# Where a weighed cache line is transposed and summed in a decoder step: one attention unit after its weighing, or two

## The chip, the cores and the metric

The kernel runs on one core of one Trainium2 chip. The metric is the device time of one execution in microseconds (us), lower is better. A difference of under 0.5% is treated here as no change.

## What is computed

The reference is one layer of a decoder step: 1024 prompt tokens and, beside them, 8 single new tokens, each with a past of 4096 tokens in a paged cache. The part that matters here is two attentions that share a stretch of the kernel.

For the prompt, each of the 8 heads attends over compressed blocks (all heads in one go), over selected blocks and over a window:

```
s = einsum('bsgrd,bkgd->bsgrk', q, k) * SCALE + bias
p = masked_softmax(s, mask)
o = einsum('bsgrk,bkgd->bsgrd', p, v)
```

For the 8 new tokens, the past rows of the cache are first compressed, 32 rows to a block, with one weight for each row and channel:

```
past_c = pool_c[layer, page_table].reshape(DB, past_len, 2, N_KV, HEAD_DIM)
summ   = einsum('bnlcgd,cld->bncgd', blk(past_c), cmp_pos)
blocks = einsum('bncgd,cde->bncge', summ, cmp_proj)
```

The kernel reads the 8 x 4096 past rows as 32 "lines" n = 0 to 31: each is 128 blocks by 8 rows of 256 numbers (1 MB, gathered by page number), and four lines make up one sequence. `summ` needs each line multiplied by its weights, the 8 rows of each block added up, and the result with blocks along the free axis.

## The kernel before, in words

**Attention units.** The prompt's attention is a list of 136 units a (`attention_units`): for each of 8 query tiles of 128 tokens (tile 0 to 7) one unit for the compressed branch, then for each head one for the selected branch (tile i has 128(i+1) columns) and one for the window (at most 640 columns). A unit passes through four steps, each engine being programmed by a loop over a that runs them with fixed lags:

- TensorE (`PE`), at its step a: the scores SC(a); the transposes TR(a-2) of the probabilities of unit a-2; the product PV(a-3) with the values; then whatever `BETWEEN` lists for a.
- VectorE (`DVE`), at its step a: adds the bias to SC(a) and takes the maximum (L2279, the window's first part L2275); then `add_line`, if one is due; then adds PV(a-3) into the output (L2308); then weighs a line (`weigh_line`), if one is due.
- ScalarE (`ACT`), at its step a, in this order: the exponential of unit a (it needs the DVE's maximum), then the copy of TR(a-2) out of PSUM, which PE's PV(a-2) needs.

Each engine runs its own list in order.

**Lines.** `LINE_AT` puts line n at unit a = 2 + 3n: units 2, 5, ..., 95, in tiles 0 to 5. At the end of its step a the DVE multiplies the whole gathered line by its weights (`weigh_line`, a 128x2048 multiplication, L1846). PE then transposes the 16 blocks of 128x128 with accumulation, which adds up the 8 rows (key `sT`, `add_tr`, L683; 16 matmuls). The DVE adds the 128x256 result to `summ` (`add_line`; L2166 for the first line of a sequence, a tensor_tensor of L1846 with 128x256 after that). Before the change PE does `sT` at the end of its step a+1 and the DVE adds at its step a+2.

**PSUM.** There are four slots of two banks; every result takes the next slot in the order that `psum_plan` writes down, and PE waits until the result four places earlier has been read out (`open_`, `read_out`). `sT` is one of the results in this order, so where it stands also sets which older result each of its neighbours waits for. With no `sT` near by, SC(a) waits for PV(a-5) to be read, TR(a-2) for SC(a-1) to be read by the DVE, and PV(a-3) for the copy of TR(a-3), which it needs anyway.

**Gathers.** The lines come into three buffers (`gring[n % 3]`). POOL's queue (`past_line`, L1323) issues the gather of line n+1 when `sT` of line n-2 has released the buffer; at each new row group (n = 8, 16, 24) it also loads new weights `posB` (L1337, two transfers), after the weighing of line n-1, and the weighing of line n waits for them. The SP queue takes no part in this stretch.

**Lines of the trace.** Helpers record all operations under their own line: L675 is any matmul (SC as `kL,qS` and `kH,qS`; PV as `A 128x64`), L679 the transposes TR, L683 `sT`, L1434 any activation, L1846 any tensor_tensor of the DVE.

Of the kernel before, what the change touches and what calls it, by code (L numbers as in the profile page):

```python
# [75 lines left out]
def token_tile(i):  # L76

    return (i * P, P) if i < NT else (T, DB)
# [15 lines left out]

SUMS_AT = 2
LINE_AT = {SUMS_AT + 3 * n: n for n in range(4 * DB)}
BETWEEN = {a + 1: [("sT", n)] for a, n in LINE_AT.items()}
BETWEEN.update({SUMS_AT + 3 * 4 * DB + 1 + 2 * b: [("sP", b)] for b in range(DB)})
BETWEEN.update({122: ["sc"], 124: ["sps", "scT"], 127: ["sov", "ix1"], 130: ["ix2"]})

# [42 lines left out]
def psum_plan():  # L143
# [17 lines left out]
    for a in range(n + AHEAD + 1):  # L161
# [4 lines left out]
        if a > AHEAD:  # L166
            order.append(("PV", a - AHEAD - 1))
        order += BETWEEN.get(a, [])
    order += [("glu", m, c) for m in range(2) for c in range(2)]
# [27 lines left out]
def hymba_step(nc, x_prompt, x_sample, cache_kv_cmp, cache_kv_sel, cache_kv_win, state_ssm_re, state_ssm_im,  # L197
# [8 lines left out]
    with ctx:  # L206
# [196 lines left out]
        def slot(key):  # L403
            s = U[key] % 4
            return PS[:, 2 * s:2 * s + 2, :].rearrange("p a b -> p (a b)")
# [108 lines left out]
        def full(eng, key):  # L514

            eng.wait_ge(filled, U[key] + 1)

        def read_out(eng, key):

            eng.wait_ge(emptied[U[key] % 4], U[key] // 4 + 1)  # L520

        def free(ins, key):

            ins.then_inc(emptied[U[key] % 4], 1)
# [55 lines left out]

        split = [(("wo", m), first_wo + m) for m in range(8)] + [(item, first_ffn + n) for n, item in enumerate(ffn)]
        split_number = {n: i for i, (_, n) in enumerate(split)}
        NWO = 8

# [14 lines left out]
        def _(sp):  # L599
# [17 lines left out]
            def past_parameters():  # L617
# [10 lines left out]
                for c in range(2):  # L628
                    for h in range(2):
                        sp.dma_start(pblk[64 * h:64 * h + 64, c, 64 * h:64 * h + 64], cmp_proj[0, c]).then_inc(pos_in, 16)  # L630

            for it, (src, kt, _) in enumerate(stream):
                if it == 2:
                    state_parameters()
# [30 lines left out]
        def _(pe):  # L665
# [249 lines left out]
            for a in range(n_at + AHEAD + 1):  # L915
# [37 lines left out]
                if t >= 0:  # L953
# [14 lines left out]
                    ins.then_inc(filled, 1)  # L968
                for key in BETWEEN.get(a, []):
                    compressed_branch(key)  # L970
# [458 lines left out]
        def _(act):  # L1429
# [3 lines left out]
            def f(out, in_, func=ACT.Copy, **kw):  # L1433
                return a_.activation(out, in_, func, **kw)  # L1434
# [143 lines left out]
            def compressed_branch(key):  # L1578
                if key[0] == "sP":
                    b = key[1]  # L1580
                    full(act, key)
                    own.step(f(kcTs[:, b], slot(key)[:, 0:P]))
                    free(f(vcs[:, b], slot(key)[:, P:2 * P]), key)
                elif key == "sps":
                    softmax_rows(1, pw_raw, pw_exp, Pc[0:64], 64)
                elif key == "scT":
                    full(act, key)
                    free(f(PcT, slot(key)[:, 0:64]), key)
                elif key == "sov":
                    full(act, key)  # L1590
                    free(f(osT[:, 0], slot(key)[:, 0:64]), key)
                elif key == "ix1":
                    full(act, key)
                    free(f(p15[0:SLOTS], slot(key)[0:SLOTS, 0:64]), key)
# [27 lines left out]
            for a in range(n_at + AHEAD + 1):  # L1622
                if a < n_at:
                    i, h, br, _, nk = AT[a]
                    if br == 1 and i * NH + h + 2 < NT * NH:
                        queries_hi(i * NH + h + 2)
                if a < n_at and br == 0:
                    act.wait_ge(c_raw, i + 1)
                    f(Pm[:, a % NPM, 0:NH * nk], Pm[:, a % NPM, 0:NH * nk], ACT.Exp, scale=SC).then_inc(exp_ready, 1)
                elif a < n_at:  # L1630

                    r = a % 8 + (40 if br == 2 and i >= 4 else 0)
                    read_out(act, ("SC", a))
                    f(Pm[:, a % NPM, 0:nk], Pm[:, a % NPM, 0:nk], ACT.Exp, bias=st[:, r:r + 1], scale=-1.0,
                      accum_out=st[:, 16 + a % 8:17 + a % 8]).then_inc(exp_ready, 1)
                t = a - AHEAD
                if 0 <= t < n_at:
                    key, nk = ("TR", t), AT[t][4]
                    full(act, key)
                    if t >= 2:  # L1640
                        full(act, ("PV", t - 2))
                    rows, w = (nk, NH * P) if AT[t][2] == 0 else (P, nk)
                    free(f(PT[0:rows, t % 2, 0:w], slot(key)[0:rows, 0:w]), key)
                for key in BETWEEN.get(a, []):
                    compressed_branch(key)
# [195 lines left out]
        def _(dve):  # L1841
# [3 lines left out]
            def tt(out, a, b, op=ALU.mult):  # L1845
                return v.tensor_tensor(out, a, b, op)  # L1846
# [304 lines left out]
            def weigh_line(n):  # L2151

                k = n // DB
                dve.wait_ge(gat[n % 3], 16 * (n // 3 + 1))
                dve.wait_ge(posB_in, 32 * (k + 1))
                r = gring[n % 3].rearrange("p (r c g d) -> p (r c) g d", r=ROWS, c=2, g=2)
                tt(r, r, posB.rearrange("p r (c d) -> p (r c) d", c=2).unsqueeze(2)
                   .to_broadcast([P, 2 * ROWS, NKV, HD])).then_inc(weighted, 1)

            def add_line(n):  # L2160

                k, b = n // DB, n % DB
                key = ("sT", n)
                full(dve, key)
                if k == 0:
                    free(v.tensor_copy(summ[:, b], slot(key)[:, 0:256]), key)  # L2166
                else:
                    read_out(dve, ("sT", n - DB))
                    free(tt(summ[:, b], summ[:, b], slot(key)[:, 0:256], ALU.add), key)
                if k == 3:  # L2170
                    read_out(dve, key)
                    dve.sem_inc(summ_ready, 1)
# [57 lines left out]
            for a in range(n_at + AHEAD + 1):  # L2230
# [49 lines left out]
                                                    scalar=start, op0=ALU.add, op1=ALU.min,  # L2280
                                                    accum_out=mx if not done else st[:, 40 + r:41 + r]), key)

                if a - 2 in LINE_AT:
                    add_line(LINE_AT[a - 2])
                if t + 1 >= 0 and t + 1 < n_at:
                    own.settle()
                    if AT[t + 1][2] == 0:
# [32 lines left out]
                if a in LINE_AT:  # L2320
                    weigh_line(LINE_AT[a])
                for key in BETWEEN.get(a, []):
                    compressed_branch(key)
# [60 lines left out]
            for i in range(NT + 1):  # L2384
                c0, n = token_tile(i)
# [154 lines left out]
            for it, item in enumerate(ffn):  # L2540
                if it + 1 < FFN_ITEMS:
                    weights_lo(NWO + it + 1)
                if item[0] == "u":

                    n = item[1] % FG
# [56 lines left out]
```

## Time and profile before

| what | value |
|---|---|
| median of 3 runs | 2282.97 us (2277.53 to 2290.36) |
| profiled execution | 2290.61 us |
| its span, first to last instruction | 2288.8 us |
| PE busy over the span | 2026.6 us (89%) |
| DVE busy | 955.0 us (42%) |
| ACT busy | 621.3 us (27%) |
| mean granted TensorE clock | 0.908 of 2.4 GHz |

The stretch with lines runs from 425 to 732 us of the span. A timeline row gives start, duration, engine, line, operation, what it writes and reads, and in brackets how long the engine had been idle before it and what ended that. A matmul's end is modelled; the distance between the starts of two groups of matmuls says more on how long a group takes than its duration.

### The profile page before, as it was taken

To read this page: it belongs to the slowest core of one execution; us is meant where nothing else is said; L and a number is where in the kernel's file an instruction comes from. 1 tells how busy PE (TensorE), PEld (TensorE's weight loads), DVE (VectorE), ACT (ScalarE), POOL (GpSimd) and SP (SyncE) were. 2 spreads that over 40 slices of the span, in tenths; PEclk is the share of its full clock that TensorE was granted. 3 is DMA by queue.
4 is the path that set the end of the run, shared out by engine and by line. 5 is a ranking of instruction groups with operands and counts; after the bars stand their busy time and mean duration, and the time that the engine had idled before them with its cause. 6 is when DMAs were issued, how large, how long until landed. Compare 5 with 4: busy or idle time off the path is not lost. (4 is left out here: it accounts for less than half of the span.)

```text
span 2288.8 us, 29590 instructions
## 1 busy us (share of the span) xinstructions
PE 2026.6 (89%) x11972; PEld 1755.1 (77%) x11972; DVE 955.0 (42%) x2315; ACT 621.3 (27%) x1220; POOL 136.7 (6%) x228
## 2 busy tenths in 40 slices
PE   6799899678999988675989999599999999999994
PEld 5586554577888876444986686599999999999993
DVE  6838926457676552014331041513232232313235
ACT  4022111424445543222342233511111111111112
POOL 2000102211110002200000100000000000000000
PEclk8899999779999989675989889599999999999997
DMA  5040031333330016740320201011111111211102
GB/s 158 24 154 15 26 100 46 124 123 123 127 110 35 1 23 141 164 97 10 120 74 10 101 1 56 19 35 51 36 54 49 44 49 40 59 39 51 36 19 83
DMA packets 121150, 150.20 MB, mean 66 GB/s; under 512 B 13232, under 2 KB 104544, under 8 KB 114840
## 3 DMA queue, kind: packets, MB, share of 16 engines
q0 software_dynamic: 16000, 76.43, 11.2%
q1 hardware_dynamic: 103144, 66.02, 9.9%
q10 hardware_dynamic: 1872, 5.86, 0.7%
q8 instruction: 96, 1.57, 0.3%
q14 instruction: 38, 0.31, 0.0%
HBM read 140.17 MB, written 12.31 MB: 67 GB/s over the span
## 5 line engine op out<-in xcount | busy, mean ns | idle before, releaser
L675 PE MATMUL PS<-A 128*128 128x64 f32 (+15 forms) x3728 | 714.8, 349 | 31.1 <-ACT A L1434 14.3
L675 PEld LDWEIGHTS PS<-A 128*128 128x128 f32 (+4 forms) x3728 | 525.0, 195 | 211.0 <-issue 84.4
L679 PE MATMUL PS<-ident,A 128*128 128x128 f32 (+9 forms) x1512 | 251.3, 314 | 135.4 <-DMA A<-new_selected_row 35.6
L679 PEld LDWEIGHTS PS<-ident,A 128*128 128x128 f32 (+9 forms) x1512 | 196.5, 157 | 176.8 <-DMA A<-new_selected_row 38.7
L1434 ACT ACTIVATE A<-PS 128x344 f32<-128x344 f32 (+17 forms) x378 | 209.4, 570 | 426.5 <-PE PS L675 342.7
L1846 DVE TENSOR_TENSOR A<-A 128x16 f32<-128x16 f32 (+12 forms) x273 | 215.2, 796 | 119.6 <-ACTq L1734 109.2
L675 PE MATMUL PS<-hH,wL 128*128 128x344 f32 x1056 | 224.7, 322 | 6.1 <-issue 6.1
L675 PE MATMUL PS<-hL,wH 128*128 128x344 f32 x1056 | 224.8, 322 | 0.0
L675 PE MATMUL PS<-hH,wH 128*128 128x344 f32 x1056 | 223.9, 320 | 0.0
L675 PEld LDWEIGHTS PS<-hH,wL 128*128 128x128 f32 x1056 | 177.5, 189 | 7.3 <-issue 7.3
L1434 ACT ACTIVATE A<-A,st 128x640 f32<-128x640 f32 (+9 forms) x149 | 116.7, 784 | 234.6 <-DVE st L2279 216.4
L675 PEld LDWEIGHTS PS<-hL,wH 128*128 128x128 f32 x1056 | 178.2, 189 | 0.0
L675 PEld LDWEIGHTS PS<-hH,wH 128*128 128x128 f32 x1056 | 177.6, 189 | 0.0
L1846 DVE TENSOR_TENSOR wL<-wRaw,wH 128x1024 fp32r<-128x1024 f32 (+2 forms) x76 | 82.1, 1082 | 208.2 <-ACT wH L1434 208.0
L1846 DVE TENSOR_TENSOR A<-A,PS 128x688 f32<-128x688 f32 (+2 forms) x136 | 82.4, 640 | 117.8 <-PE PS L675 114.5
L1434 ACT ACTIVATE wH<-wRaw 128x1024 fp32r<-128x1024 f32 (+2 forms) x76 | 71.7, 944 | 214.1 <-PE PS L675 214.1
L675 PE MATMUL PS<-gH,wL 128*128 128x344 f32 x528 | 114.8, 326 | 8.5 <-DVE A L1846 4.2
L675 PE MATMUL PS<-gL,wH 128*128 128x344 f32 x528 | 113.0, 323 | 0.0
L675 PE MATMUL PS<-gH,wH 128*128 128x344 f32 x528 | 112.3, 321 | 0.0
L1846 DVE TENSOR_TENSOR gRaw<-gRaw,PS 128x688 f32<-128x688 f32 (+1 forms) x44 | 28.5, 688 | 183.8 <-PE PS L675 183.8
L683 PE MATMUL PS<-ident,A 128*128 128x128 f32 x512 | 81.2, 326 | 23.0 <-DVE A L1846 22.9
L675 PEld LDWEIGHTS PS<-gH,wL 128*128 128x128 f32 x528 | 88.0, 190 | 14.9 <-issue 14.9
(273 smaller groups left out, 1899.8 us busy)
## 6 DMA issues: line engine op xcount, KB each, us to landing
wRaw<-in_ffn_wi SPq DMA_DIRECT2D x44, 512.0 KB, 3.8
wRaw<-in_ffn_wo SPq DMA_DIRECT2D x28, 384.0 KB, 3.2
A<-in_cache_mem_kv POOLq DMA_DIRECT2D x16, 512.0 KB, 7.3
A<-in_x_prompt SPq DMA_DIRECT2D x8, 512.0 KB, 7.7
A<-in_w_in SPq DMA_DIRECT2D x8, 512.0 KB, 11.0
A<-in_xkv SPq DMA_DIRECT2D x8, 512.0 KB, 4.0
A<-bias_by_distance POOLq DMA_DIRECT2D x8, 512.0 KB, 3.7
wRaw<-in_w_out SPq DMA_DIRECT2D x8, 512.0 KB, 6.6
```

The lines of the kernel that those rows point to most:

```text
L675: return nc.tensor.matmul(out, lhsT=lhsT, rhs=rhs, start=start, stop=stop, skip_group_check=True)
L679: return nc.tensor.transpose(out, in_, ident[b:b + n, b:b + n])
L683: return nc.tensor.matmul(out, lhsT=in_, rhs=ident[:, :], is_transpose=True, start=start, stop=stop, skip_group_check=True)
L1434: return a_.activation(out, in_, func, **kw)
L1846: return v.tensor_tensor(out, a, b, op)
```

## The change

The transposes of line n (`sT`) move from the end of PE's step a+1 to the end of its step a+2, in the PSUM order as well; the DVE's `add_line` moves from its step a+2 to its step a+3. As POOL's next gather into a buffer waits for `sT`, each gather from the fourth on is issued one unit later. Nothing is added or left out, and the weighing stays where it is.

```diff
 SUMS_AT = 2
 LINE_AT = {SUMS_AT + 3 * n: n for n in range(4 * DB)}
-BETWEEN = {a + 1: [("sT", n)] for a, n in LINE_AT.items()}
+BETWEEN = {a + 2: [("sT", n)] for a, n in LINE_AT.items()}
...
-                if a - 2 in LINE_AT:
-                    add_line(LINE_AT[a - 2])
+                if a - 3 in LINE_AT:
+                    add_line(LINE_AT[a - 3])
```

## Rows read from the trace of the kernel before

**Rows 1.** Windows: us, busy of each engine, PEclk, DMA share, GB/s.

```profile
425.00:515.00 90.00, 70.61 (x376) 63.73 (x376) 52.98 (x215) 27.58 (x102) 10.57 (x11) 0.67 0.34 109
...
572.00:726.00 154.00, 143.37 (x1118) 131.06 (x1118) 111.62 (x376) 71.38 (x158) 14.30 (x15) 0.98 0.31 101
```

**Rows 2.** Waits from 425 to 726 us: in total, times, longest.

```profile
POOL A L1323 <- PE PS L683: 206.3, 24, 18.1
ACT A L1434 <- DVE st L2279: 164.0, 90, 5.7
...
PE PS L683 <- DVE A L1846: 22.9, 24, 3.3
...
DVE A L1846 <- DMA A<-in_cmp_pos: 3.8, 2, 2.3
```

**Rows 3.** Timeline of one line's period in tile 5 (line 29, unit 89).

```profile
701.29 2.29 DVE L1846 TENSOR_TENSOR A<-A 128x2048 f32<-128x2048 f32 x1
...
703.63 1.97 PE L683 MATMUL PS<-ident,A 128*128 128x128 f32 x16 [0.17 <-DVE A L1846]
...
704.99 0.94 ACT L1434 ACTIVATE A<-A,st 128x768 f32<-128x768 f32 x1 [2.98 <-DVE st L2279]
...
705.35 0.48 PE L675 MATMUL PS<-kL,qS 128*128 128x512 f32 x1
...
705.92 0.78 ACT L1434 ACTIVATE A<-PS 128x768 f32<-128x768 f32 x1
...
706.85 0.74 PE L679 MATMUL PS<-ident,A 128*128 128x128 f32 x5 [0.62 <-ACT A L1434]
...
707.43 1.45 PE L675 MATMUL PS<-A 128*128 128x64 f32 x12
...
708.69 0.47 PE L675 MATMUL PS<-kL,qS 128*128 128x512 f32 x1
...
711.65 2.28 DVE L1846 TENSOR_TENSOR A<-A 128x2048 f32<-128x2048 f32 x1
```

**Rows 4.** Timeline of one period in tile 2 (line 14, unit 44).

```profile
559.98 1.97 PE L683 MATMUL PS<-ident,A 128*128 128x128 f32 x16 [1.03 <-DVE A L1846]
...
561.55 0.47 ACT L1434 ACTIVATE A<-PS 128x384 f32<-128x384 f32 x1
...
562.16 0.52 PE L679 MATMUL PS<-ident,A 128*128 128x128 f32 x3
...
562.34 0.56 DVE L2279 CUSTOM_DVE_ANT_0 A<-PS,A 128x384 f32<-128x384 f32 x1 [1.05 <-PE PS L675]
...
562.51 0.78 PE L675 MATMUL PS<-A 128*128 128x64 f32 x6
...
562.82 0.42 DVE L1846 TENSOR_TENSOR A<-A,PS 128x256 f32<-128x256 f32 x1
...
564.64 0.55 DVE L2279 CUSTOM_DVE_ANT_0 A<-PS,A 128x384 f32<-128x384 f32 x1
...
565.44 2.28 DVE L1846 TENSOR_TENSOR A<-A 128x2048 f32<-128x2048 f32 x1
```

**Rows 5.** Timeline of one period in tile 0 (line 2, unit 8).

```profile
450.08 3.67 PE L683 MATMUL PS<-ident,A 128*128 128x128 f32 x16 [1.37 <-DVE A L1846]
...
451.17 0.26 ACT L1434 ACTIVATE A<-PS 128x128 f32<-128x128 f32 x1
...
454.11 0.29 DVE L2279 CUSTOM_DVE_ANT_0 A<-PS,A 128x128 f32<-128x128 f32 x1 [2.99 <-PE PS L675]
...
455.85 0.28 DVE L2279 CUSTOM_DVE_ANT_0 A<-PS,A 128x128 f32<-128x128 f32 x1
...
456.38 2.28 DVE L1846 TENSOR_TENSOR A<-A 128x2048 f32<-128x2048 f32 x1
```

**Rows 6.** DMA issues: count, median us from issue to landing.

```profile
A<-in_cache_kv_cmp,pline POOLq DMA_INDIRECT x32, 5.7
```

**Rows 7.** Timeline, PE alone, after the wait for the second load of weights.

```profile
577.01 3.45 PE L683 MATMUL PS<-ident,A 128*128 128x128 f32 x16 [2.11 <-DVE A L1846]
```

## The prediction

> **What bounds the kernel now.** I read the windows first, to find the stretch that the change touches, and how busy each engine is in it. PE is busy 143.4 of 154 us from 572 to 726 us, and 70.6 of 90 us from 425 to 515 us, where its mean granted clock is only 0.67 [rows 1]. So PE is close to the bound in the later tiles; in the first ones something else leaves it holes. The table of waits names them: before `sT` PE waits 22.9 us in 24 waits for the DVE, that is, for the weighing [rows 2]. These 22.9 us are all that the change can take away directly. The same table has the number that warns: ACT waits 164.0 us for the DVE's maximum. While the DVE weighs for 2.29 us, the next maximum is late, the exponential behind it is late, and the copy of TR, which stands behind that exponential in ACT's list, is late too.
>
> The timeline shows this as a chain [rows 3]. The weighing ends at 703.58. ACT's exponential of the next unit starts at 704.99, after 2.98 us of idling, and only then, at 705.92, does ACT copy TR(88). PE meanwhile does `sT` (703.63), then SC(91) (705.35), and still has to wait 0.62 us for that copy before TR(89) at 706.85. In tile 2 the copy ends at 562.02 and the transposes of TR start at 562.16 [rows 4]: here `sT` and the scores cover the latency almost exactly. **So `sT` is PE's cover for the latency that the weighing causes on ACT.** The 22.9 us is the part that isn't covered.
>
> **The change, step by step.** It removes PE's wait for the weighing: one unit later the line has long been weighed. That is worth up to 0.17 us a period in tile 5 [rows 3], 1.03 us in tile 2 [rows 4] and 1.37 us in tile 0 [rows 5].
>
> What is late next? With `sT` gone from the end of step a+1, PE goes on to SC(a+2). Its slot is free (it now waits for PV(a-3), read before the weighing), so it runs under the weighing. Then TR(a) must wait until the DVE has read SC(a+1), which comes after the weighing, and PV(a-1) must wait for ACT's copy of TR(a-1), the late one. Only behind PV(a-1) comes `sT`. Before, when that copy came, PE had `sT` and SC(a+2) behind it and only TR(a) and PV(a-1) to do; after, it has SC(a+2) and TR(a) behind it and PV(a-1) and the whole of `sT` to do. The lists are in order, so nothing else can be pulled forward.
>
> Tile 5, line 29. PE takes up its work 0.15 us after the copy, at 706.85. After the change that is PV(88): 1.26 us (707.43 to 708.69), to 708.11. Then `sT`: 1.72 us (703.63 to 705.35), to 709.83. There SC(92) starts, which before started at 708.69 [rows 3]. What follows up to the next weighing is in the same order, so that weighing is **1.14 us late**.
>
> Tile 2, line 14. PE resumes at 562.16 with PV, 0.78 us, then starts `sT` at 562.94. Before, the DVE's pass over the next scores came 2.36 us after the start of `sT` (559.98 to 562.34); the same distance gives the pass over SC(a+3) at 565.30, before 564.64. From there to the weighing it was 0.80 us, and `add_line` (0.42, some 0.34 of it not overlapped) now stands in between: 566.44 for 565.44 [rows 4], **1.0 us late**. In tile 5 `add_line` costs nothing: PV's sum, which the weighing stands behind, comes later. If that cover went it would be 0.34 us there too.
>
> Tile 0, line 2. The copy ends at 451.43; PV is two matmuls where tile 2 has six, at half the clock: 0.5 us as an estimate from rows 4. So `sT` starts at 452.0 instead of 450.08, the DVE's pass comes 4.03 us later (450.08 to 454.11), at 456.05 for 455.85, and the weighing 0.53 + 0.34 us behind that at 456.9 for 456.38 [rows 5]: **0.5 us late**.
>
> Lines 0 to 4 lie in tile 0, 5 to 10 in tile 1, 11 to 31 in tiles 2 to 5. Sum: 5 x 0.5 + 6 x 0.75 (tile 1, taken halfway between its neighbours) + 21 x 1.07 (mean of tiles 2 and 5) = 29.5 us. Bounds: 20 us, if a third of it is absorbed by slack that I don't see; 32 x 1.3 = 42 us, if each period pays the whole of `sT` less a TR (1.72 less some 0.4).
>
> **DMAs and the other queues.** Each gather is issued one unit later, about 3.45 us (10.36 us for three units in rows 3). From its issue to the weighing there were eight units, some 27 us, for a landing of 5.7 us [rows 6]; seven are left. Nothing, as long as seven units last more than about 7 us. On POOL's list the loads of `posB` stand behind the gather that now waits longer; but that `sT` (unit 3n-2 after the change) still comes before the weighing that `posB` waits for (3n-1), so they aren't issued later. The weighing stood 3.8 us in all for two of these loads [rows 2]. They are issued at the weighing before, and the next is now some 0.75 us later, so the stall shrinks by about 1.5 us. Bounds: 3.8 us gained; or 11 us lost, if a gather that now runs beside each of the three loads holds it up by 3.7 us (two thirds of a landing). I take -1.5. SP's queue isn't passed. The last `add_line` moves to unit 98, ahead of the first reader of the sums at 99: nothing.
>
> **The clock.** PE's holes change shape: from one before `sT` to two, with a TR between them. In tile 5 the holes are some 0.9 and 1.3 us, within 2.8 us. In the trace `sT` ran at the higher level of 2.4 GHz (16 in 1.97 us) after a hole of 1.03 us [rows 4], at the lower of 1.2 GHz (3.67 us) after 1.37 us in a tile of thin work [rows 5], and at the lower (3.45 us) after 2.11 us [rows 7]. The new pair lies in between. A fall costs the difference of `sT` at the two levels, 1.7 us, and something on its neighbours: 2 us. In tiles 2 to 5 there are 21 periods: 0 to 42 us. The longest unbroken hole, 1.3 us, is nearest to the row at 1.03, so I take one period in five: 8 us.
>
> The Trainium skill, page "TensorE: Matmul & The Clock Gate", section "HAM oscillation — how this bites in real kernels", says that short bursts of matmuls with waits between them make the clock fall back to its lower level in every iteration. By that rule all 21 periods would pay: 42 us in place of 8. The trace of before agrees for the first tiles (0.67 in rows 1) and not for the later ones (0.98), whose holes are shorter; it doesn't show the new holes.
>
> **Sum.** 29.5 - 1.5 + 8 = +36 us. The profiled execution took 2290.6 us and would take 2326.6; the median of the runs, 2282.97, is 7.6 us below the profiled one, and on it the forecast is **2319 us**.
>
> **Rivals.** *The wait simply goes* (faster): the 22.9 us are gained and PV(a-1) finds its copy done. Time 2283 - 23 = 2260 us. It decides wherever SC(a+2) and TR(a) last longer than the way from the end of the weighing to the copy. For it: the waits in rows 2 are real. Against it: that way is 3.1 us in tile 5 (703.58 to 706.70), while SC and TR take 2.1 us even with their wait in them (705.35 to 707.43), and in tile 0 it is 1.4 us with less work still.
>
> *The hole only moves* (no change): PE's wait before `sT` turns into an equal one before TR(a) and PV(a-1), as if the DVE's chain alone set the period. 2283 us. For it: PE is idle a fifth of the time in the first window [rows 1]. Against it: in tile 5 PE has 0.17 us to give back and is charged 1.14. That the change doesn't do what it says comes to the same time; the two edits are plain, and I give that no chance of its own.
>
> *The clock falls in every period*: 29.5 - 1.5 + 42 = +70 us, 2353 us. This is what the skill's rule named above would make of it. For it: 2.8 us in which PE does little but one TR. Against it: PE works without a hole for the rest of a period of 10 us.
>
> **How the numbers follow.** The forecast (later by a lost cover, few falls) 0.68; the clock in every period 0.13; the wait simply goes 0.10; the hole only moves 0.09. Faster by over 0.5% (about what a measurement can tell here, 11 us) is the third case: 0.10. Within it are the fourth and a sliver of the first, where the lower bound meets the gain at `posB`: 0.12. Slower: 0.78. The range runs from 2284, just above no change, to 2358, just above the clock's case; outside lie the gain, half of the no-change case and what the bounds above would add to the clock's case, some 0.2.
>
> **What would show it.** Right: no wait of L683 for the DVE; in its place waits of L679 for the DVE's pass (L2279) and of the `A 128x64` matmuls of L675 for ACT, together some 2 us a period; weighings 11.5 us apart in tile 5 instead of 10.4; the stretch with lines some 36 us longer and the rest unchanged. The clock term shows in the granted clock from 572 to the end of the lines: about 0.95 by my sum (four falls of some 4 us in 190), 0.8 or less by the rival (21 of them). Wrong: weighings no further apart than before, TR copies that are done when PE comes to PV, or `sT` beside a busy DVE with no new hole on PE.

## The result, and the profile after

The changed kernel takes 2339.25 us (median of 4 runs, 2333.69 to 2342.31), the kernel before 2280.25 us beside it (4 runs, 2276.04 to 2290.36). The measured ratio is 1.0223, with a 95% interval of 1.0191 to 1.0254; the two medians alone would give 1.0259. Measured again beside three later kernels, on one chip, it was 1.0213 (1.0177 to 1.0249). It is slower and in the range, 20 us above the forecast of 2319 us. Between the two profiled executions it is 48.0 us, where 36 us were forecast.

All of it lies in the stretch with lines. From the last weighing to the end of the span it is 1566.8 us after and 1567.0 us before. (In the traces of the other kernels this rest lies between 1558.0 and 1572.5 us, so the times of single traces are not compared below, but the distances between weighings.) The weighings show where the time went. First the timeline of VectorE after the change, at lines 0, 11 and 31 (start, duration, engine, line, operation):

```profile
426.32 2.28 DVE L1846 TENSOR_TENSOR A<-A 128x2048 f32<-128x2048 f32 x1
...
536.98 2.28 DVE L1846 TENSOR_TENSOR A<-A 128x2048 f32<-128x2048 f32 x1
...
770.10 2.29 DVE L1846 TENSOR_TENSOR A<-A 128x2048 f32<-128x2048 f32 x1
```

Read in the same way from each run's timeline, the times between these three weighings are the yardstick for everything below. In the experiments the time against before is taken on one chip: the kernel before took 2291.62 us (31 runs) on that of the first four, 2290.57 us (10 runs) on that of the last four.

| kernel | lines 0 to 11 (tiles 0, 1) | lines 11 to 31 (tiles 2 to 5) | time against before |
|---|---|---|---|
| before | 104.0 us | 189.9 us | 1 |
| after | 110.7 | 233.1 | 1.0223 |
| after, copy first | 95.8 | 191.9 | 0.9978 |
| after, holes filled | 90.7 | 212.6 | 1.0023 |
| after, holes filled, sum early | 106.2 | 213.4 | 1.0125 |
| after, copy first and filled | 98.8 | 189.2 | 0.9945 |
| sT ahead of TR | 95.5 | 193.1 | 0.9979 |
| before, copy first | 100.3 | 187.0 | 0.9966 |
| before, copy first, filled in tiles 0, 1 | 88.2 | 191.5 | 0.9928 |

After the change 43.2 us are lost in tiles 2 to 5 and 6.7 us in tiles 0 and 1. The table of waits from 425 to 775 us (waiting engine, who ended it; us, times, longest) says by what:

```profile
ACT A L1434 <- DVE st L2279: 210.0, 79, 5.5
...
PE PS L679 <- DVE st L2279: 37.1, 29, 2.3
...
PE PS L675 <- ACT A L1434: 18.3, 31, 1.1
```

PE's wait before `sT`, 22.9 us before [rows 2], has no row any more. In its place PE waits 37.1 us for VectorE before TR, and 18.3 us for ScalarE before the products. The same waits in the kernel before, from 425 to 726 us, were

```profile
PE PS L675 <- ACT A L1434: 7.3, 15, 0.9
...
PE PS L679 <- DVE st L2279: 0.9, 3, 0.4
```

The period of line 29, the answer to [rows 3], shows both holes, and that they are those of the prediction:

```profile
747.57 2.28 DVE L1846 TENSOR_TENSOR A<-A 128x2048 f32<-128x2048 f32 x1
...
749.56 0.48 PE L675 MATMUL PS<-kL,qS 128*128 128x512 f32 x1
...
751.26 0.94 ACT L1434 ACTIVATE A<-A,st 128x768 f32<-128x768 f32 x1 [2.98 <-DVE st L2279]
...
751.38 0.74 PE L679 MATMUL PS<-ident,A 128*128 128x128 f32 x5 [0.93 <-DVE st L2279]
...
752.20 0.79 ACT L1434 ACTIVATE A<-PS 128x768 f32<-128x768 f32 x1
...
753.13 1.52 PE L675 MATMUL PS<-A 128*128 128x64 f32 x12 [1.02 <-ACT A L1434]
...
754.49 1.92 PE L683 MATMUL PS<-ident,A 128*128 128x128 f32 x16
...
756.17 0.48 PE L675 MATMUL PS<-kL,qS 128*128 128x512 f32 x1
...
759.13 2.28 DVE L1846 TENSOR_TENSOR A<-A 128x2048 f32<-128x2048 f32 x1
```

SC(91) now starts while VectorE still weighs (749.56). TR(89) waits 0.93 us until VectorE has read SC(90); PV(88) waits 1.02 us more for ScalarE's copy (752.20, behind the exponential), and `sT`, long ready, stands behind it. Weighing to weighing is 11.56 us, before 10.36 us [rows 3]. In this period the clock was up. In most it wasn't. The windows (us, busy and count of PE, PEld, DVE, ACT, POOL, then the granted clock), for the same times as [rows 1] (fewer units fall into them now):

```profile
425.00:515.00 90.00, 70.38 (x360) 63.90 (x359) 49.49 (x203) 24.98 (x95) 9.85 (x11) 0.63 0.30 100
...
572.00:726.00 154.00, 133.11 (x874) 121.13 (x874) 90.56 (x316) 57.58 (x136) 16.18 (x17) 0.83 0.29 98
```

The granted clock of the later stretch fell from 0.98 to 0.83. Of the 21 `sT` of lines 11 to 31, 14 took 2.9 us or more (before, 2). One of them, on PE's timeline in tile 3:

```profile
640.09 0.63 PE L679 MATMUL PS<-ident,A 128*128 128x128 f32 x4 [0.96 <-DVE st L2279]
641.42 1.23 PE L675 MATMUL PS<-A 128*128 128x64 f32 x8 [0.70 <-ACT A L1434]
642.44 3.46 PE L683 MATMUL PS<-ident,A 128*128 128x128 f32 x16
```

Two holes of 0.96 and 0.70 us stand before this slow `sT`. But the length of the holes doesn't tell the slow ones from the fast ones: at line 29 above they are 0.93 and 1.02 us, and at line 12 in tile 2, below, 1.95 and 0.59 us, and both times `sT` takes 1.92 us.

```profile
554.03 0.52 PE L679 MATMUL PS<-ident,A 128*128 128x128 f32 x3 [1.95 <-DVE st L2279]
555.15 0.85 PE L675 MATMUL PS<-A 128*128 128x64 f32 x6 [0.59 <-ACT A L1434]
555.84 1.92 PE L683 MATMUL PS<-ident,A 128*128 128x128 f32 x16
```

### The profile page after: what moved, and what is told of

It is laid out like the page before. It is cut to its first block and busy times, and to the rows that moved or that the text cites. A ratio compares the mean times of both kernels' runs of the same rounds, so it can differ in the third digit from the quotient of the medians.

```text
span 2336.9 us, 29590 instructions
## 1 busy us (share of the span) xinstructions
PE 2058.7 (88%) x11972; PEld 1785.7 (76%) x11972; DVE 955.6 (41%) x2315; ACT 620.3 (27%) x1220; POOL 136.5 (6%) x228
## 5 line engine op out<-in xcount | busy, mean ns | idle before, releaser
L675 PE MATMUL PS<-A 128*128 128x64 f32 (+15 forms) x3728 | 726.4, 353 | 39.7 <-ACT A L1434 24.0
L675 PEld LDWEIGHTS PS<-A 128*128 128x128 f32 (+4 forms) x3728 | 534.5, 198 | 223.3 <-issue 85.2
L679 PE MATMUL PS<-ident,A 128*128 128x128 f32 (+9 forms) x1512 | 253.2, 315 | 165.2 <-DVE st L2279 37.1
L683 PE MATMUL PS<-ident,A 128*128 128x128 f32 x512 | 100.6, 380 | 0.0
```

The costliest lines, as they stand in the source:

```text
L675: return nc.tensor.matmul(out, lhsT=lhsT, rhs=rhs, start=start, stop=stop, skip_group_check=True)
L679: return nc.tensor.transpose(out, in_, ident[b:b + n, b:b + n])
L683: return nc.tensor.matmul(out, lhsT=in_, rhs=ident[:, :], is_transpose=True, start=start, stop=stop, skip_group_check=True)
```

## The experiments

None of these kernels leaves out any of the computation; those that "fill" do some of it several times over.

**The copy first.** In the unit behind a weighing, ScalarE copies TR(a-1) ahead of the exponential of unit a+1:

```diff
             for a in range(n_at + AHEAD + 1):
+                first = a - 1 in LINE_AT
+                if first:
+                    copy_out(a - AHEAD)
...
-                t = a - AHEAD
-                if 0 <= t < n_at:
...
+                if not first:
+                    copy_out(a - AHEAD)
```

> The changed kernel, but in the unit behind each weighing ScalarE copies TR(a-1) before it does the exponential of unit a+1 instead of behind it. Theory (lost cover: PV(a-1), with sT behind it, waits for that copy): PE's waits for ScalarE before the products, 18.3 us in the changed kernel, go to under 4 us, the waits of TR for VectorE (37.1 us) stay, and the time falls by 18 us and some us of recovered clock, to 2300 to 2325 us. Rival 1 (the slot that TR(a) waits for sets the period, the copy is hidden): PE waits as long in all, 2330 to 2345 us. Rival 2 (the later gathers or the later sums cost the time): no change, 2339 us.

Measured: 2285.25 us, 0.9978 of before (0.9956 to 1.0001). The whole loss of 2% is gone, more than I had expected (2300 us at the least). The waits of this kernel, 425 to 775 us:

```profile
PE PS L679 <- DVE st L2285: 38.3, 30, 2.4
...
PE PS L675 <- ACT A L1434: 1.0, 2, 0.6
```

PE's wait for the copy is down from 18.3 to 1.0 us, as expected, and the wait of TR is as long as it was, 38.3 us. So the slot that TR waits for is not what costs, the first rival falls. As gathers and sums are as late as in the changed kernel, so does the second. Line 29 of this kernel:

```profile
695.79 0.81 ACT L1434 ACTIVATE A<-PS 128x768 f32<-128x768 f32 x1 [0.62 <-PE PS L679]
...
698.35 0.94 ACT L1434 ACTIVATE A<-A,st 128x768 f32<-128x768 f32 x1 [1.56 <-DVE st L2285]
...
698.46 0.74 PE L679 MATMUL PS<-ident,A 128*128 128x128 f32 x5 [0.96 <-DVE st L2285]
...
699.03 1.45 PE L675 MATMUL PS<-A 128*128 128x64 f32 x12
...
700.32 1.92 PE L683 MATMUL PS<-ident,A 128*128 128x128 f32 x16
```

The copy (695.79) runs beside the weighing, when ScalarE has nothing else to do; PV follows TR at once. With one hole a period in place of two the clock hardly falls in the later tiles any more: 3 of the 21 `sT` of lines 11 to 31 are slow, in place of 14, and the granted clock from 572 to 726 us is 0.99:

```profile
572.00:726.00 154.00, 140.32 (x1131) 130.24 (x1130) 111.46 (x383) 76.22 (x163) 14.22 (x15) 0.99 0.28 93
```

So this run takes away both the wait and most of the falls, and doesn't say how the loss is shared between them.

**The holes filled.** SC(a+2) and TR(a) are repeated into their own slots, with the same result:

```diff
+def FILL(a):
+    if a - 2 not in LINE_AT:
+        return 0, 0
+    return [(3, 5), (2, 4), (1, 2), (1, 2), (1, 2), (1, 2)][min(a // 17, 5)]
...
-                        for c in range(0, nk, 512):
+                        for c in [c for _ in range(1 + FILL(a)[0]) for c in range(0, nk, 512)]:
...
-                        for c in range(0, nk, P):
+                        for c in [c for _ in range(1 + FILL(a)[1]) for c in range(0, nk, P)]:
```

> The changed kernel, with PE's two new holes filled by repeating, in step a+2, the scores SC(a+2) (1 to 3 times more) and the transposes TR(a) (2 to 5 times more) into the same slots; the result of a repetition is the same. Theory (on top of the lost cover the clock falls in most periods, some 25 of the 59 us): sT runs at the higher level in nearly all of tiles 2 to 5 (16 matmuls in 1.9 us, against 14 of 21 at 3 us and more), and the time falls to 2305 to 2322 us, above before by the lost cover alone, some 27 us. Rival (the clock is no cause, PE simply has more to wait for): no faster than 2335 us, or slower by the added work, up to 2355 us.

Measured: 2297.08 us, 1.0023 of before (1.0000 to 1.0046). Useless matmuls make the changed kernel some 2% faster. The windows of this kernel:

```profile
425.00:515.00 90.00, 71.14 (x552) 65.14 (x552) 60.70 (x248) 31.18 (x117) 11.51 (x12) 0.92 0.38 123
...
572.00:726.00 154.00, 149.50 (x1149) 139.10 (x1147) 99.03 (x332) 64.43 (x142) 13.72 (x15) 0.94 0.28 93
```

PE's dependencies are those of the changed kernel; the clock differs, and the repeated work. Between lines 11 and 31, 233.1 - 212.6 = 20.5 us go with the falls that the filling prevents, and 212.6 - 189.9 = 22.7 us stay. The theory had some 25 and 27 us for these two. But the second part isn't the lost cover alone. Behind lines 22 and 23 the clock fell in the filled kernel too, and the repeated matmuls, slow then, ran on for 2 to 3 us behind the end of the copy:

```profile
624.13:638.05 13.92, 13.92 (x86) 12.58 (x87) 8.20 (x28) 5.53 (x12) 0.94 (x1) 0.75 0.27 95
638.05:651.45 13.40, 13.40 (x86) 12.87 (x86) 7.13 (x27) 4.11 (x9) 2.88 (x3) 0.75 0.32 85
```

These two periods are 3.0 and 3.7 us longer than before. The periods in which the granted clock is 1.00 in both kernels measure the cover more cleanly: without that of line 15, where the kernel before waits for weights, there are 13, and the filled kernel is 1.06 us longer in each on average, some 0.1 of it repeated work that ran past the copy. The time came out lower than expected because of something I had overlooked: tiles 0 and 1, whose clock was low before as well (0.67 in [rows 1], 0.92 here), gain 13.3 us over the kernel before.

**The copy first in the kernel before.** The same edit of ScalarE's list, with `sT` and the sum where they were.

> The kernel before, with ScalarE's copy of TR(a-1) ahead of the exponential of unit a+1 in the unit behind each weighing. Theory (before, sT and SC(a+2) cover the latency of that copy almost wholly): 0 to 10 us faster than before, 2270 to 2280 us; it takes away only the waits of PE for ScalarE, some 10 us. Rival (the copy isn't what sets PE's pace in either kernel): no change, 2280 us.

Measured: 2281.99 us, 0.9966 (0.9945 to 0.9988). That is under half a per cent, no change by the measure of this document, and at the edge of the expected size. PE's waits for ScalarE, which were to go, are hardly shorter: from 425 to 726 us 9.6 us before the products and 0.4 us before TR, in the kernel before 7.3 and 2.8 us. So the copy behind the exponential costs next to nothing where `sT` stands ahead of TR, which agrees with `sT` as its cover.

**`sT` ahead of TR.** In step a+2, but between SC(a+2) and TR(a), with the sum at step a+2:

```diff
-BETWEEN = {a + 1: [("sT", n)] for a, n in LINE_AT.items()}
+BETWEEN = {}
...
         if a < n:
             order.append(("SC", a))
+        if a - 2 in LINE_AT:
+            order.append(("sT", LINE_AT[a - 2]))
...
                     ins.then_inc(filled, 1)
+                if a - 2 in LINE_AT:
+                    compressed_branch(("sT", LINE_AT[a - 2]))
                 t = a - AHEAD
```

> sT in PE's step a+2 as in the change, but between SC(a+2) and TR(a) instead of at the end; the sum goes back to VectorE's step a+2. Theory (what counts is that sT stands ahead of the work that waits for the copy, not the unit): close to before, 2275 to 2295 us, though sT now waits for the slot of SC(a+1), some 1 us behind the weighing. Rival (sT one step later is what costs, by the gathers or by the larger distance to the weighing): 2320 us and more.

Measured: 2287.20 us, 0.9979 (0.9956 to 1.0002), as the theory has it. `sT` is a whole unit's scores later than before, and its gather too, and nothing is lost. PE's waits, 425 to 775 us:

```profile
PE PS L685 <- DVE st L2283: 33.3, 29, 2.1
...
PE PS L677 <- ACT A L1438: 7.6, 18, 0.9
```

The wait for the slot now stands before `sT` (L685), and the products (L677) wait no longer for ScalarE than before the change. One step later isn't what costs; to stand behind TR(a) and PV(a-1) is. That it is PV's wait for the copy, and not TR's for its slot, the copy-first run shows.

**The change again, on the chip of the next three.**

> The changed kernel as it is, so that it stands against the other kernels of these runs on one chip. Both theories: 1.018 to 1.026 of before, 2330 to 2345 us; in the trace some 43 us more between the weighings of lines 11 and 31, of which about 21 us with the clock and 23 us without.

Measured: 2340.89 us, 1.0213 (1.0177 to 1.0249); 233.1 us from line 11 to 31, as in the first trace.

**The kernel before, copy first, its hole ahead of `sT` filled in tiles 0 and 1.**

```diff
+    if a - 1 not in LINE_AT:
+        return 0, 0
+    return [(0, 7), (0, 4), (0, 0), (0, 0), (0, 0), (0, 0)][min(a // 17, 5)]
```

> The kernel before with the copy of TR(a-1) ahead of the exponential behind each weighing, and PE's hole ahead of sT filled in tiles 0 and 1 alone by repeating TR(a-1) (7 and 4 times more, into the same slot). Theory (PE's holes let the clock fall in tiles 0 and 1 of the kernel before as well, where 9 of 11 sT ran at the lower level): the weighings of lines 0 and 11 lie 88 to 93 us apart instead of 104, the rest as in the kernel with the copy first alone, the time 0.990 to 0.996 of before. Rival (thin work sets the clock there, whatever fills the hole): sT stays at the lower level in tiles 0 and 1, 0.996 to 1.000 of before.

Measured: 2271.28 us, 0.9928 (0.9902 to 0.9955), faster than both kernels and the lowest ratio of all. Lines 0 to 11 take 88.2 us, as the theory had it; 9 of these 11 `sT` now run at the higher level, as against 2 before, and the granted clock from 425 to 515 us is 0.91 for 0.67. The rival falls.

**The change with both cures**: the copy first, and SC(a+2) repeated (3, 2 and then 1 times more).

> The changed kernel with both cures: the copy of TR(a-1) first, and the one hole that is left filled by repeating SC(a+2) (1 to 3 times more). Theory (lost cover and clock are two separate costs, each with its own cure): the cover's 23 us between the weighings of lines 11 and 31, which filling alone left, is gone (187 to 193 us there, against 212.6), and the first tiles stay at the 88 to 92 us that filling gave; 0.990 to 0.997 of before. Rival (the copy mattered only through the clock): like filling alone, 1.000 to 1.005 of before.

Measured: 2276.63 us, 0.9945 (0.9923 to 0.9967). Lines 11 to 31 take 189.2 us: what filling alone had left is gone. The rival falls. Tiles 0 and 1 I had wrong, with 98.8 us for 88 to 92; but the profiled run, at 2286.25 us, is the slowest of the kernel's six (from 2274.40), so how they stand in the others is open.

**Filled, with the sum a step earlier.** `add_line` back in VectorE's step a+2:

```diff
-                if a - 3 in LINE_AT:
-                    add_line(LINE_AT[a - 3])
+                if a - 2 in LINE_AT:
+                    add_line(LINE_AT[a - 2])
```

> The changed kernel with both holes filled by repetition as before, and add_line back in VectorE's step a+2, ahead of sT's end, so that VectorE waits for sT there. Theory (add_line lies between the maximum and the weighing in tiles 0 to 2, 0.34 us a period, and costs nothing in tiles 3 to 5): 0 to 6 us faster than filling alone, 0.999 to 1.003 of before. Rival (the later sum is a main part of the loss): 15 us faster or more, under 0.996. Rival (VectorE, waiting for sT, is late elsewhere): 5 us slower or more, over 1.005.

Measured: 2317.33 us, 1.0125 (1.0094 to 1.0156). The theory was wrong here, and the last rival right: tiles 0 and 1 lose 15.5 us. Tiles 2 to 5 seem unchanged (213.4 for 212.6 us), but only because the clock doesn't fall behind lines 22 and 23 here, which gives back 4.8 us; the other periods are 5.6 us longer in all. The waits of this kernel:

```profile
DVE A L1853 <- PE PS L690: 66.5, 24, 4.9
DVE A L2173 <- PE PS L690: 28.2, 8, 4.5
...
PE PS L682 <- DVE A L2315: 4.9, 14, 0.6
```

VectorE stands 94.7 us behind `sT`, with the adding up of PV(a-1) queued behind it; and PE then waits for that, because PV(a) needs its slot, though only 4.9 us in all. So with the holes filled the later sum is no cost but a help; the changed kernel without filling wasn't tried. How much of the 15.5 us is these waits and how much the clock, which was lower too (0.75 for 0.92 from 425 to 515 us), wasn't separated.

## Why the prediction was right, and where it was off

**The mechanism** was right in each step of tiles 2 to 5. The 22.9 us of waits went, TR now waits for its slot and PV for the copy, `sT` comes last. The copy-first run shows that the wait for the late copy is the cause, the run with `sT` ahead of TR that the place of `sT` is.

**The lost cover** was forecast at 1.07 us a period in tiles 2 to 5, 22.5 us in all. In the changed kernel the clock stayed up, as before, in the periods after lines 24, 25, 26, 29 and 30 (granted 1.00): they are longer by 1.22, 0.96, 1.21, 1.20 and 0.77 us, 1.07 on average. Line 29 was worked out at 1.14 us and took 1.20. These five lie in tiles 4 and 5; for tiles 2 and 3 only the filled run speaks, with its 1.06 us over all four. The 22.7 us that filling left are near the 22.5 forecast partly by luck, as the clock has a share in them. The 0.34 us for the later sum in tiles 0 to 2 no run measures by itself.

**Tiles 0 and 1** were forecast at 7.0 us, 2.5 and 4.5, less the gain at the weights: 6.7 us measured, 1.4 in tile 0 and 5.3 in tile 1. That the sum comes out is luck in part. At the weights the wait of 3.8 us [rows 2] has no row left, so that term was 3.8, not 1.5 us, of it 2.3 us in tile 1 (line 8) and 1.5 us in tile 2 (line 16); and all 11 `sT` of these tiles are now slow, 9 before, a fall of the clock (0.67 to 0.63) that the prediction had put at nothing there. The gathers, issued a unit later, hold nothing up: no weighing waits for a DMA any more.

**The clock** is the term that failed: "The longest unbroken hole, 1.3 us, is nearest to the row at 1.03, so I take one period in five: 8 us." It was two periods in three, 14 of 21 where the kernel before had 2, and some 21 us (20.5 us that filling gave back; 43.2 less 20 periods of 1.07 us is 21.8). The price of a fall was near enough: 20.5 us over 12 more falls is 1.7 us, for the 2 us taken. The count was wrong, at two points. The 1.3 us had been worked out in tile 5 alone; in tiles 2 and 3 PE's wait before TR is up to 1.95 us. And the longest hole isn't what decides: line 12 kept the higher level behind that 1.95, line 20 lost it behind 0.96 and 0.70. What the runs show is that the second hole of the period matters: without it (copy first) 3 of 21 `sT` were slow, with both filled 1. Which pairs make the clock fall and which don't stays open.

The rule of the Trainium skill that was weighed there is from the page "TensorE: Matmul & The Clock Gate", section "HAM oscillation — how this bites in real kernels". Its case is a kernel whose bursts of matmuls are shorter than the waits for DMAs between them, and whose clock falls in every iteration. Here PE is busy for 133.1 of 154 us, so it isn't the same case; still the trace, with 14 of 21 and 0.83 as the granted clock, lies nearer to a fall in every period than to one in five.

**The sum.** The two distances give 43.2 + 6.7 = 49.9 us; between the profiled executions it is 2338.59 - 2290.61 = 48.0 us, as the first weighing comes 1.7 us earlier than before. Of the 12 us by which this exceeds the 36 us, the clock is the cause: it took some 13 us more than its 8, and the others, with tiles 0 and 1 and the weights taken together, are off by some 2 us at most.

**The rivals:** that the wait simply goes, and that the hole only moves, are out. The clock in every period was two thirds true, and the measured 2339 us lie between the forecast (2319) and that rival (2353).

## What to carry to other kernels

A wait on the bottleneck engine is only worth removing after asking what runs next and what that waits for: here the wait came just before 16 matmuls that covered a longer latency on another engine, and moving them behind the work that needs this latency cost more than the wait. When a long instruction makes an engine late, look at the lists of the engines behind it: a copy that stood behind a late exponential, which it doesn't need, was the whole loss, and swapping the two cost nothing in either kernel. Don't price the clock by the longest hole; try filling the holes with repeated work. That tells a clock loss from a dependency in one run, if the granted clock of that run is read period by period, as the repeated work can itself run late.

## What the runs showed of the hardware that wasn't expected

Two holes in most periods, of 0.4 to 1.5 us, left the granted clock from 572 to 726 us at 0.83 (14 of 21 `sT` at the lower level, as 3.46 us for 16 matmuls behind holes of 0.96 and 0.70 us). One hole a period of about the same length before TR (copy first) left it at 0.99. The length of the holes doesn't sort the single periods: behind 0.93 and 1.02 us, and behind 1.95 and 0.59 us, `sT` ran at the higher level. Nor does the clock fall behind holes alone. In the filled kernel PE had no hole from 624 to 638 us, and yet the granted clock went from 1.00 to 0.50 at 638 us, after 16 products of only 20 rows by 64 columns (a timeline row, then two windows with the granted clock third from the end):

```profile
635.34 2.00 PE L682 MATMUL PS<-vc,A 20*128 20x64 f32 x16
...
636.00:638.00 2.00, 2.00 (x17) 1.85 (x16) 0.74 (x4) 1.26 (x3) 0.00 (x0) 1.00 0.90 258
638.00:640.00 2.00, 2.00 (x12) 2.00 (x12) 2.00 (x3) 0.00 (x0) 0.00 (x0) 0.50 0.63 266
```

Repeating matmuls in the holes raised the granted clock of the first tiles from 0.63 to 0.92 and took 110.7 us down to 90.7, below the 104.0 us of the kernel before, though each unit there has only 128 or 256 columns.
